# Layer 1's last quarter: the factors that merge the attention groups, computed in two halves of heads

### What is the reference?

```python
def odd_mixer(h, w_in, w_out, past):
    ...
    for gi, (window, dil) in enumerate(DIL_PATTERNS):
        q, k, v = q_all[:, :, gi], k_all[:, :, gi], v_all[:, :, gi]
        if past is None:
            o, lse = window_attn_prompt(q, k, v, dil, slopes, None)
        ...
        outs.append(o)
        lses.append(lse)
    wts = jax.nn.softmax(jnp.stack(lses), axis=0)
    o = jnp.sum(wts[..., None] * jnp.stack(outs).astype(jnp.float32), axis=0)
    return o.reshape(bsz, t_len, DIL_Q).astype(h.dtype) @ w_out, tuple(new_state)
```

### What was edited?

For the last quarter alone, the factors are made in two calls, for heads 0 and 1 at slot 83 and heads 2 and 3 at slot 85 (one call at slot 85 before). Each call has all of its small instructions, 16 copies each way included, at half the columns, its own exponential on ScalarE, and its own half of the multiplication of o_q. The first call waits for 12 of the 16 tiles. The first merge moves from slot 87 to slot 85, and so ahead of the second sample event ("sb" at slot 86) in the order of the small events. The other quarters keep one call. The diff, cut:

```diff
@@ small_events
-        out += [(b + 29, 7, "mg", qd, 0), (b + 30, 3, "mg", qd, 1)]
+        out += [(b + 27, 7, "mg", qd, 0), (b + 30, 3, "mg", qd, 1)] if qd == 3 else [(b + 29, 7, "mg", qd, 0), (b + 30, 3, "mg", qd, 1)]
...
+LAST_FACTORS = (25, 27)
@@ ScalarE, slots
-                if z - 27 in SLOT0:
+                if z - 27 in SLOT0[:3]:
                     act.wait_ge(f_diff, SLOT0.index(z - 27) + 1)
                     nc.scalar.activation(ex1[:], ex1[:], ACT.Exp).then_inc(f_exp, 1)
+                if z - SLOT0[3] in LAST_FACTORS:
+                    pair = LAST_FACTORS.index(z - SLOT0[3])
+                    act.wait_ge(f_diff, 4 + pair)
+                    e = ex1[:, :, 8 * pair:8 * pair + 8]
+                    nc.scalar.activation(e, e, ACT.Exp).then_inc(f_exp, 1)
@@ VectorE
-            def factors_diff(qd):
-
-                A, B = st1[:, qd % 2, 0], st1[:, qd % 2, 1].rearrange("p k (h r) -> p k h r", h=4)
-                dve.wait_ge(p1_done, 16 * (qd + 1))
+            def factors_diff(qd, h0=0, h1=4):
+
+                cols = slice(4 * h0, 4 * h1)
+                A, B = st1[:, qd % 2, 0, :, cols], st1[:, qd % 2, 1].rearrange("p k (h r) -> p k h r", h=4)
+                dve.wait_ge(p1_done, 16 * qd + (16 if h1 == 4 else 12))
                 for t in range(4):
                     for r in range(4):
-                        z = nc.vector.tensor_copy(bx[32 * r:32 * r + 32, :, :, t], B[32 * t:32 * t + 32, :, :, r])
+                        z = nc.vector.tensor_copy(bx[32 * r:32 * r + 32, :, h0:h1, t], B[32 * t:32 * t + 32, :, h0:h1, r])
...
-            def factors_out(qd):
+            def factors_out(qd, h0=0, h1=4):
...
                 for t in range(4):
                     for r in range(4):
-                        z = nc.vector.tensor_copy(dst[32 * t:32 * t + 32, :, r], src[32 * r:32 * r + 32, :, t])
+                        z = nc.vector.tensor_copy(dst[32 * t:32 * t + 32, h0:h1, r], src[32 * r:32 * r + 32, h0:h1, t])
                 if qd < 3:
                     z.then_inc(f_ready, 1)
                     return
                 st.link(z)
-                dve.wait_ge(o1_done, 64)
-                for x in range(2):
-                    for grp, f in enumerate((fs1[:, 0], fbx[:])):
-                        f = f.rearrange("p (h t o) -> p t h o", h=4, o=1)[:, :, 2 * x:2 * x + 2].to_broadcast([P, 4, 2, HEAD_DIM])
-                        rows = o_q[:, grp, :, 2 * x:2 * x + 2]
-                        z = nc.vector.tensor_tensor(rows, rows, f, ALU.mult)
-                    z.then_inc(o_scaled, 1)
+                dve.wait_ge(o1_done, 60 if h0 == 0 else 64)
+                for grp, f in enumerate((fs1[:, 0], fbx[:])):
+                    f = f.rearrange("p (h t o) -> p t h o", h=4, o=1)[:, :, h0:h1].to_broadcast([P, 4, 2, HEAD_DIM])
+                    rows = o_q[:, grp, :, h0:h1]
+                    z = nc.vector.tensor_tensor(rows, rows, f, ALU.mult)
+                z.then_inc(o_scaled, 1)
@@ VectorE, slots
-                if z - 27 in SLOT0:
+                if z - 27 in SLOT0[:3]:
                     factors_diff(SLOT0.index(z - 27))
+                if z - SLOT0[3] in LAST_FACTORS:
+                    pair = LAST_FACTORS.index(z - SLOT0[3])
+                    factors_diff(3, 2 * pair, 2 * pair + 2)
...
-                if z - 27 in SLOT0:
+                if z - 27 in SLOT0[:3]:
                     factors_out(SLOT0.index(z - 27))
+                if z - SLOT0[3] in LAST_FACTORS:
+                    pair = LAST_FACTORS.index(z - SLOT0[3])
+                    factors_out(3, 2 * pair, 2 * pair + 2)
```

More of the change, by code:

```diff
@@ L2300, in factors_diff @@
                 for t in range(4):
                     for r in range(4):
-                        z = nc.vector.tensor_copy(bx[32 * r:32 * r + 32, :, :, t], B[32 * t:32 * t + 32, :, :, r])
+                        z = nc.vector.tensor_copy(bx[32 * r:32 * r + 32, :, h0:h1, t], B[32 * t:32 * t + 32, :, h0:h1, r])
                 st.link(z)
-                nb = bx[:, 0].rearrange("p h t -> p (h t)")
-                st.link(nc.vector.tensor_tensor(low1[:], A[:, 0], nb, ALU.min))
-                nc.vector.tensor_tensor(ex1[:, 0], low1[:], A[:, 0], ALU.subtract)
@@ L2307, in factors_diff @@
-                nc.vector.tensor_tensor(ex1[:, 1], low1[:], nb, ALU.subtract).then_inc(f_diff, 1)
-            def factors_out(qd):
-                A = st1[:, qd % 2, 0]
-                dve.wait_ge(f_exp, qd + 1)
-                if qd:
[L2314 to L2320, removed]
+                nb = bx[:, 0].rearrange("p h t -> p (h t)")[:, cols]
@@ new lines, in factors_diff @@
+                st.link(nc.vector.tensor_tensor(low1[:, cols], A[:, 0], nb, ALU.min))
+                nc.vector.tensor_tensor(ex1[:, 0, cols], low1[:, cols], A[:, 0], ALU.subtract)
+                nc.vector.tensor_tensor(ex1[:, 1, cols], low1[:, cols], nb, ALU.subtract).then_inc(f_diff, 1)
+            def factors_out(qd, h0=0, h1=4):
+                cols = slice(4 * h0, 4 * h1)
+                A = st1[:, qd % 2, 0, :, cols]
+                dve.wait_ge(f_exp, qd + (2 if h0 else 1))
+                if qd:
+                    dve.wait_ge(o_scaled, min(qd, 3))
+                f0, f1, low = fs1[:, 0, cols], fs1[:, 1, cols], low1[:, cols]
+                nc.vector.tensor_tensor(f0, A[:, 1], ex1[:, 0, cols], ALU.mult)
+                st.link(nc.vector.tensor_tensor(f1, bx[:, 1].rearrange("p h t -> p (h t)")[:, cols], ex1[:, 1, cols], ALU.mult))
+                st.link(nc.vector.tensor_tensor(low, f0, f1, ALU.add))
+                st.link(nc.vector.reciprocal(low, low))
+                nc.vector.tensor_tensor(f0, ex1[:, 0, cols], low, ALU.mult)
+                st.link(nc.vector.tensor_tensor(f1, ex1[:, 1, cols], low, ALU.mult))
```

### What does the profiler show before the change?

The page is one execution under the profiler, slowest core; times in us unless marked ns, Lnnn a source line. Parts: engine busy times, 40 slices in busy tenths (PEclk is TensorE's granted clock), DMA queues, the critical chain, the costliest instruction groups (busy, mean ns, idle before and its releaser), DMA issues.

```text
span 2303.6 us, 41834 instructions
## 1 busy us (share of the span) xinstructions
PE 2171.5 (94%) x17582; PEld 2051.3 (89%) x17582; DVE 1341.2 (58%) x2068; ACT 753.9 (33%) x1430; POOL 420.9 (18%) x338
## 2 busy tenths in 40 slices
PE   8988999988899999999999999999999789999997
PEld 7988778877789999999999988988988669999997
DVE  5786667655655655546557556466566556344353
ACT  4322445554443312212323423323322333121121
POOL 1000111111121111110046344155145200000000
PEclk9999999979999999999999999999999889999998
DMA  5334455555459889998557577467468627777774
GB/s 177 144 140 148 149 174 163 159 173 177 144 198 310 312 304 311 314 306 286 204 158 223 150 227 228 148 182 241 135 181 259 217 83 256 255 270 253 270 263 171
DMA packets 308064, 487.45 MB, mean 212 GB/s; under 512 B 49440, under 2 KB 285584, under 8 KB 304544
## 3 DMA queue, kind: packets, MB, share of 16 engines
q1 hardware_dynamic: 284528, 273.25, 38.2%
q10 hardware_dynamic: 12416, 178.70, 21.5%
q0 software_dynamic: 10944, 32.98, 4.4%
HBM read 450.01 MB, written 212.05 MB: 287 GB/s over the span
## 4 chain that ended last, share of the span: by engine, by line
PE 71%; DVE 12%; issue 9%; ACT 5%; POOL 1%; SPq 1%; ACTq 0%; DMA 0%; DVEq 0%; POOLq 0%
PE gp L2469 33%; PE gp L3038 17%; PE gp L2614 5%; PE gp L2824 3%; DVE cacc L1697 2%; PE mp L2917 2%; PE mp L2988 1%; POOL at_f L3104 1%; DVE sc_t L2272 1%; PE mp L2896 1%; ACT w_hi L1091 1%; PE mp L2885 1%; PE mp L2557 1%; DVE decay L1796 1%; DVE cacc L1694 1%
## 5 line engine op out<-in xcount | busy, mean ns | idle before, releaser
L3038 PE MATMUL gp<-a_hi,w_hi 128*128 128x272 f32 x1152 | 347.5, 303 | 2.0 <-DVE q_t L2197 2.0
L3038 PE MATMUL gp<-a_lo,w_hi 128*128 128x272 f32 x1152 | 332.6, 290 | 0.0
L3038 PE MATMUL gp<-a_hi,w_lo 128*128 128x272 f32 x1152 | 331.1, 289 | 0.0
L2469 PE MATMUL gp<-a_hi,w_hi 128*128 128x272 f32 x1456 | 305.1, 291 | 23.5 <-DVE cin L1686 12.4
L2469 PE MATMUL gp<-a_lo,w_hi 128*128 128x272 f32 x1456 | 301.8, 289 | 0.0
L2469 PE MATMUL gp<-a_hi,w_lo 128*128 128x272 f32 x1456 | 300.7, 288 | 0.0
L2469 PEld LDWEIGHTS gp<-a_hi,w_hi 128*128 128x128 f32 x1456 | 230.9, 189 | 27.8 <-DVE cin L1686 14.2
L3038 PEld LDWEIGHTS gp<-a_hi,w_hi 128*128 128x128 f32 x1152 | 217.4, 189 | 25.5 <-issue 22.2
L2469 PEld LDWEIGHTS gp<-a_hi,w_lo 128*128 128x128 f32 x1456 | 229.3, 189 | 0.0
L2469 PEld LDWEIGHTS gp<-a_lo,w_hi 128*128 128x128 f32 x1456 | 227.8, 189 | 0.0
L3038 PEld LDWEIGHTS gp<-a_hi,w_lo 128*128 128x128 f32 x1152 | 218.1, 190 | 0.0
(11 more groups left out here) (404 smaller groups left out, 4356.8 us busy)
## 6 DMA issues: line engine op xcount, KB each, us to landing
out_dil_ks<-in_dil_k ACTq DMA_DIRECT2D x32, 2044.0 KB
out_dil_vs<-in_dil_v ACTq DMA_DIRECT2D x32, 2044.0 KB
w_raw<-in_odd_w_in SPq DMA_DIRECT2D x36, 1024.0 KB, 7.3
vs<-in_dil_v SPq DMA_DIRECT2D x67, 512.0 KB, 4.6
w_raw<-in_w_up SPq DMA_DIRECT2D x32, 1024.0 KB, 8.1
w_raw<-in_w_down SPq DMA_DIRECT2D x32, 1024.0 KB, 7.9
w_raw<-in_even_w_in SPq DMA_DIRECT2D x25, 1024.0 KB, 7.6
uk<-in_dil_k SPq DMA_DIRECT2D x32, 512.0 KB, 8.1
```

The costliest lines, as they stand in the source:

```text
L2469: m = nc.tensor.matmul(gp[:, c, h, 0:HALF], w[:, sl, k, c * P:(c + 1) * P], x[:, k, h * HALF:(h + 1) * HALF], start=n < 2, stop=n >= 46)
L3038: m = nc.tensor.matmul(out, w[:, k, n * P:(n + 1) * P], x[:, k, h * HALF:(h + 1) * HALF], start=k == 0 and j == 0, stop=k == last_k and j ...
```

### What were the times without the change?

| What | Before |
|---|---|
| Time, median of 3 runs | 2304.59 us |
| Lowest and highest run | 2299.68, 2312.1 us |
| The profiled execution's own time | 2305.35 us |
| Span of the profiled execution | 2303.6 us |
| TensorE matmul busy | 2171.5 us (94%) |
| VectorE busy | 1341.2 us (58%) |
| ScalarE busy | 753.9 us (33%) |
| GpSimd busy | 420.9 us (18%) |
| Granted TensorE clock, mean | 0.971 |
| Chain that ended last: TensorE, VectorE, issue, ScalarE | 71%, 12%, 9%, 5% |

### What was expected?

The last tiles' chain through VectorE, ScalarE and TensorE, then factors and two merges, was taken to set the output projection's start. +7.5 - 1.25 - 4.4 + 1.3 gave about +3 us: 2308 us, range 2301 to 2316.

### Did it help?

About level: a run takes 0.27% more time than it did.

The changed kernel took 2310.65 us, median of 20 runs (2302.53 to 2321.78), the kernel before beside it 2302.94 us (2294.31 to 2318.84). The ratio is 1.0027, 95% interval [1.0015, 1.0039], or about 6 us more (3.5 to 9); the medians differ by 7.7 us, which lies within that. Run again later beside 27 runs of the kernel before, the same kernel gave 1.0021 [1.0006, 1.0036], about 5 us. A small loss.

The account below looks back on a forecast made before the run.

Parts of the forecast that it names:

- Half the columns cost nearly the same: First half's copies on VectorE in layer 1's tail: paid by number (16 in 2.87 us), so half width saves little.
- The last tile starts about 7.5 us later: VectorE in layer 1's tail: the first half, ahead of the last tile's scores, delays that tile by about 7.5 us.
- The multiplications' saving of 1.25 us: End of layer 1's mixer: half of the four multiplications of o_q leaves the path, saving 1.25 us of 2.50.
- Merge and high part saved, 4.4 us: Ahead of the output projection: first merge and its high part run beside the second half's factors, saving about 4.4 us.
- 1.3 for the sample event behind the first merge: Between the two merges: one added round trip of the second sample event, costing about 1.3 us (estimate).
- TensorE's clock: Strongest other way: TensorE, idle some 7 us more, runs last units, merge and projection slower, some 9 us, ending at 2317.
- the sum: Layer 1's tail: delay, two savings and added round trip, +7.5 - 1.25 - 4.4 + 1.3, about +3 us.
- The hold of ScalarE for the factors' exponential: ScalarE in layer 1's tail: holds the tile before the last for the exponential, hidden behind the same 7.5 us delay.

### Why was the prediction right, and which of its terms were not?

The kernel got slower by 0.27%, because half of the merge's factors (8.56 us in one piece on VectorE) now stand ahead of the last tile's scores (VectorE's bias and maximum step) and delay them by 6.92 us, and TensorE, short of work meanwhile, falls to half its clock: from the last tile's transposition to the last sample units it takes 5.89 us, 3.45 before, and VectorE gets on 2.4 us later. The saving behind that, 1.2 us of multiplications and 3.0 us of merging, is smaller. Two runs show it. With 48 small copies (8.47 us) put alone in that place of the old kernel, the last tile came 6.9 us late and the kernel took 8.5 us more (ratio 1.0037 [1.0020, 1.0053]). With the changed kernel's instructions laid in small pieces into VectorE's idle times, merges and order as changed, it took 4 us less than the old kernel (0.9982 [0.9969, 0.9995]).

Point by point:

- Forecast: about 3 us slower, no change beyond 0.5%; 2308 us in a range of 2301 to 2316. Measured: 2310.65 us, ratio 1.0027 [1.0015, 1.0039]. The direction and the range held.
- "Half the columns cost nearly the same": 16 copies took 2.79 us, 2.87 at full width. The block was forecast to end some 9.0 us after the small low part (VectorE's step for the first sample output, just ahead of it) and took 8.56. Right.
- "The last tile starts about 7.5 us later": 6.92 us. Right in kind, a little high.
- The multiplications' saving of 1.25 us: 1.21. Right.
- Merge and high part saved, 4.4 us, less 1.3 for the sample event behind the first merge, 3.1 in all: 2.99 measured, from the multiplications' end to the projection (10.59 and 7.60 us). Right. The round trip of the sample event was 1.75 us, from the first low part's end (1878.02) to the second merge (1879.77), not 1.3. How much the early place is worth depends on the clock: with the merge put back behind the sample event, the second merge ran at full clock (2.05 us, not 3.79), and the way from the small low part to the projection's last addition was 1.3 us longer than with it early, not 3. In the old kernel the second merge stands as close behind the first and ran at half the clock (3.78 us), so why it was fast there stays open.
- TensorE's clock stood only among the ways to be wrong, at some 9 us in the last units, the merge and the projection. It was not in the sum, and that is the term that was missing: +2.42 us up to the first instructions behind the second half's exponential, where VectorE waited 2.69 us (0.18 before) for the last sample units. In the other direction the projection was 0.97 us shorter (13.30 us at a granted clock of 1.00, 14.27 at 0.85). Together that is near +1.5 us in this pair of traces, not 9. That the projection's part comes from the change isn't shown: it took 13.61 us at 0.89 in a second trace of the changed kernel, and 13.30 at 1.00 in the old kernel with the copies alone.
- The sum was near the stretch in part by luck. It gave +3.15 us, and +3.64 was measured from the small low part on: the missing 2.42 us were mostly made up by the projection's 0.97, by 0.58 of the delay, and by 0.53 by which the other steps on the last tile and the second half were shorter. By the launches the loss was 6.2 and 4.8 us.
- The hold of ScalarE for the factors' exponential was called hidden. It kept the transposed tile, ready near 1856.4, until 1858.27 and TensorE idle for 1.95 us ahead of that tile's product with V, just before the clock fell. In the run with the copies alone, without that hold, TensorE was at 1.00 up to the last tile's scores and at 0.51 behind them, and VectorE's wait for the units was 2.61 us, so the hold isn't what made that wait.

My first reading of the cause was too narrow. With the half as one block three slots earlier the last tile was no longer late, and yet the kernel was 4 us slower than before (1.0018 [1.0004, 1.0031]): the block delayed tile 12 of the 16 (counted from 0) instead, by some 4 us. With the block behind the last tile's scores nothing was delayed, and it was still no faster (1.0009 [0.9998, 1.0021]), since VectorE was then busy to the end. What counts is the piece's length against the idle time into which it is put.

What stays open: the time rose by 6.2 and 4.8 us in the two comparisons, the stretch from tile 10's scores to the projection's last residual addition by 3.0 and 3.7 in the two traces of the changed kernel (from the small low part on by 3.6 and 4.0). The other variants also lost 1.4 to 2.2 us more, or gained so much less, by the time than by the stretch. The stretch of the old kernel rests on one trace, in which tile 12, ahead of all that was changed, came late (12.75 us after tile 10; 12.0 to 12.8 in the runs that put nothing ahead of it, 11.53 with the pieces laid into the idle times), and the variants timed together share their runs of the old kernel. Whether some 2 us lie elsewhere isn't settled. The order of the variants is the same by time and by stretch, though most of the intervals of their ratios overlap.

The Trainium skill ("Perfetto Trace Analysis", the section on optimizing Scalar/DVE operations) says that where these engines aren't saturated but hold others up, breaking up instructions may let work be completed sooner. The runs here agree only for pieces that fit the idle time: split in two the work was slower (1.0027), and in pieces of up to some 3 us, each in a gap, faster (0.9982).

### What carries over to other kernels?

Work that is moved "beside" a chain is free only where every piece of it fits the idle time of its engine at that place; an engine that works in order delays the chain by the rest, and an engine that is busy 58% over the span can be the limit of one stretch. Read the idle times one by one, with what ends them and what the moved work itself waits for (6.83 us idle here, of which 4.4 were open), and lay small instructions into them rather than in one block. Where an instruction's cost hardly falls with its width (16 copies: 2.79 us at half the columns, 2.87 at full width), splitting the data nearly doubles the cost, so count instructions, not elements.

### What did the hardware show that I had not expected?

TensorE's clock fell with waits as short as these, and the fall outlasted them. In the changed kernel TensorE was busy 2.70 of the 5.00 us from 1854.9 on, with one idle time of 1.95 us; the sample units behind it ran at a granted clock of 0.52, those of the kernel before at 1.00. The groups of TensorE in the two kernels up to the products, changed kernel first (columns: line, engine, operation, tiles, shapes, count, busy us, mean ns, idle before):

```profile
L3002 PE MATMUL mp<-uq,p_both 128*32 128x256 f32 x24 | 2.6, 603 | 0.0
```

```profile
L2988 PE MATMUL mp<-uq,p_both 128*32 128x256 f32 x24 | 1.5, 383 | 0.0
```

The clock stayed at 0.50 until 1872.4, though TensorE was busy 6.36 of the last 6.40 us. The same merge of 16 matmuls took 3.79 us at 0.50 and 2.05 us at 1.00. Its place alone did not say which: 1.41 us behind another merge it ran at 1.00 in one kernel and at 0.50 in another, so a short TensorE step's price is read with the clock of its own trace.
